# Expert scores computed inside the query projection, with keys that come transposed

## The diff under test

The scores stage is gone, and its products stand in the projection's stage. The keys are handed in transposed, so that one DMA brings them as they are used. After the fourth weight row group of block n, TensorE multiplies the scores of block n - 1 into the other halves of that block's banks; those of the last block follow the last projection product. ScalarE copies the scores out. SyncE loads the first four table chunks into the ring as soon as the projection has read its last block there. The expert-input stage takes the split `h` that the projection has left in place, and its table splits use the other half of that buffer.

```diff
-    def pe(self, pe):
+    def pe(self, pe, beside=None):
...
                 last.then_inc(self.used, 1)
+                if beside is not None:
+                    beside(n, k)
...
-def stage_scores(K, S, l, q, s, keys, keys_t):
+def stage_queries(K, S, l, q, s, keys_t, norm_at):
...
+        def place(n, r):
+            return K.ps[:, product.banks(n) + r // 2, SEQ + (r % 2) * P:SEQ + (r % 2 + 1) * P]
...
+            for n, (_, c0, width, _) in enumerate(blocks):
+                product.load(sp, n, source[:, c0:c0 + width].rearrange("(k p) n -> p k n", p=P))
+                if n == 1:
+                    sp.dma_start(keys_t, K.i["peer_keys_2"][l]).then_inc(keys_loaded, 16)
+            sp.wait_ge(product.w_low, KD * 3)
+            for c in range(SLOTS):
+                sp.dma_start(K.ring[:, c * D:(c + 1) * D],
+                             K.i["peer_u_2"][l, c].rearrange("p k e -> p (k e)")).then_inc(table_loaded, 16)
+            sp.wait_ge(table_loaded, 16 * SLOTS)
...
+            def scores_out(n):
+                act.wait_ge(s_ready, n + 1)
+                b0 = product.banks(n)
+                src = K.ps[:, b0:b0 + 4, SEQ:].rearrange("p (t a) c -> p t a c", t=TT)
+                dst = s[:, :, 4 * n:4 * n + 4].rearrange("p t (a b) k -> p t a (b k)", a=2)
+                for t in range(TT):
+                    ins = nc.scalar.copy(dst[:, t], src[:, t])
+                ins.then_inc(s_out, 1)
+
+            def beside(n):
+                if n >= 2:
+                    scores_out(n - 2)
+
+            norm.act(act)
+            product.act(act, beside)
+            for n in (2, 3):
+                scores_out(n)
+            act.wait_ge(s_out, 4)
...
+            def scores(n):
+                pe.wait_ge(product.proj_out, n + 1)
+                for t in range(TT):
+                    for j in range(4):
+                        last = nc.tensor.matmul(place(n, 4 * t + j), q[:, 4 * n + j, t * P:(t + 1) * P],
+                                                keys_t[:, 4 * n + j], start=True, stop=True)
                 last.then_inc(s_ready, 1)
+
+            def beside(n, k):
+                if n == 1 and k == 3:
+                    pe.wait_ge(keys_loaded, 16)
+                if n >= 1 and k == 3:
+                    scores(n - 1)
+
+            norm.pe(pe)
+            product.pe(pe, beside)
+            scores(3)
...
-        u_t = K.split[:, 0:4 * D].rearrange("p (b w k e) -> p b w k e", b=2, w=2, k=KD)
-        h = K.split[:, 4 * D:].rearrange("p (w k t) -> p w k t", w=2, k=KD)
+        u_t = K.split[:, 4 * D:].rearrange("p (b w k e) -> p b w k e", b=2, w=2, k=KD)
+        h = K.split[:, 0:4 * D].rearrange("p (w k t) -> p w k t", w=2, k=KD)
...
-            pipeline(sp, 0, NKEYS, SLOTS, load)
+            for s in range(SLOTS):
+                sp.sem_inc(u_loaded[s], 16)
+            pipeline(sp, SLOTS, NKEYS, SLOTS, load, straight=False)
...
-            pe.wait_ge(h_ready, 1)
...
-            nc.scalar.copy(h[:, 0], K.h_t[:]).then_inc(h_high, 1)
...
-            dve.wait_ge(h_high, 1)
-            nc.vector.tensor_tensor(h[:, 1], K.h_t[:], h[:, 0].bitcast(F32), ALU.subtract).then_inc(h_ready, 1)
...
+    inputs["peer_keys_2"] = _np.asarray(inputs["peer_keys_2"]).transpose(0, 4, 1, 2, 3).reshape(DEPTH, P, HP, NKEYS)
```

More of the change, by code:

```diff
@@ L1747, in lru_mixer @@
     stage_lru(K, S, L)
-def stage_scores(K, S, l, q, s, keys, keys_t):
+def stage_queries(K, S, l, q, s, keys_t, norm_at):
     nc = K.nc
+    blocks = [("cols", n * 512, 512, q[:, 4 * n:4 * n + 4]) for n in range(4)]
     with S.open() as (block, sem):
-        loaded, kt_ready, kt_out, s_ready, s_out = (sem("loaded"), sem("kt_ready"), sem("kt_out"),
-                                                    sem("s_ready"), sem("s_out"))
+        norm = NormTranspose(K, sem, Area(K.arena, norm_at))
+        chain, keys_loaded, table_loaded = sem("chain"), sem("keys_loaded"), sem("table_loaded")
+        s_ready, s_out = sem("s_ready"), sem("s_out")
+        product = SplitProducts(K, sem, blocks)
+        source = K.i["peer_w_q_2"][l]
+        def place(n, r):
+            return K.ps[:, product.banks(n) + r // 2, SEQ + (r % 2) * P:SEQ + (r % 2 + 1) * P]
@@ L1759, in _ @@
         @block.sync
         def _(sp):
-            sp.dma_start(keys, K.i["peer_keys_2"][l].rearrange("h w k d -> k (h w) d")).then_inc(loaded, 16)
+            for n, (_, c0, width, _) in enumerate(blocks):
[6 more added lines that the diff above has]
+                             K.i["peer_u_2"][l, c].rearrange("p k e -> p (k e)")).then_inc(table_loaded, 16)
@@ new lines, in _ @@
+            sp.wait_ge(table_loaded, 16 * SLOTS)
+        @block.scalar
+        def _(act):
+            def scores_out(n):
[14 more added lines that the diff above has]
+            act.wait_ge(s_out, 4)
@@ L1763, in _ @@
         @block.tensor
         def _(pe):
[L1765 to L1773, removed]
-                last.then_inc(s_ready, 1)
+            def scores(n):
[4 more added lines that the diff above has]
+                                                keys_t[:, 4 * n + j], start=True, stop=True)
+                last.then_inc(s_ready, 1)
@@ L1776, in _ @@
+            def beside(n, k):
[6 more added lines that the diff above has]
+            scores(3)
         @block.vector
         def _(dve):
-            dve.wait_ge(kt_ready, 1)
-            nc.vector.tensor_copy(keys_t.rearrange("p n k -> p (n k)"),
-                                  K.ps[:, 0:4].rearrange("p b n -> p (b n)")).then_inc(kt_out, 1)
@@ L1781, in _ @@
[L1781 to L1786, removed]
+            norm.dve_norm(dve, Link(dve, chain))
+            norm.dve_scale(dve, K.gain[:, 1], K.shift[:, 1], product.h_ready)
+            product.dve(dve)
 def pipeline(engine, first, last, unroll, body, straight=True):
@@ L1912, in stage_expert_inputs @@
         u = K.ring[:].rearrange("p (s k e) -> p s k e", s=SLOTS, k=KD)
-        u_t = K.split[:, 0:4 * D].rearrange("p (b w k e) -> p b w k e", b=2, w=2, k=KD)
-        h = K.split[:, 4 * D:].rearrange("p (w k t) -> p w k t", w=2, k=KD)
+        u_t = K.split[:, 4 * D:].rearrange("p (b w k e) -> p b w k e", b=2, w=2, k=KD)
+        h = K.split[:, 0:4 * D].rearrange("p (w k t) -> p w k t", w=2, k=KD)
         u_loaded = [sem(f"u_loaded{n}") for n in range(SLOTS)]
-        chain, h_high, h_ready = sem("chain"), sem("h_high"), sem("h_ready")
+        chain = sem("chain")
         ut_high, ut_low = sem("ut_high"), sem("ut_low")
@@ L1926, in load @@
             def load(n, s, early):
-                if not early:
-                    sp.wait_ge(ut_low, n - (SLOTS - 1))
+                sp.wait_ge(ut_low, n - (SLOTS - 1))
                 sp.dma_start(u[:, s].rearrange("p k e -> p (k e)"),
                              table[bass.ds(n, 1)].rearrange("a p k e -> p (a k e)")).then_inc(u_loaded[s], 16)
-                if not early:
-                    store(n - SLOTS, s)
+                store(n - SLOTS, s)
             def store(n, s):
@@ L2250, in retrieval @@
     q = area.take(HP, SEQ)
-    keys = area.take(HP, P)
     keys_t = area.take(HP, P)
     s = Area(K.arena, SCORES_AT).take(TT, HP, NKEYS)
-    blocks = [("cols", n * 512, 512, q[:, 4 * n:4 * n + 4]) for n in range(4)]
-    stage_projection(K, S, K.gain[:, 1], K.shift[:, 1], K.i["peer_w_q_2"][l], blocks, area.at)
-    stage_scores(K, S, l, q, s, keys, keys_t)
+    stage_queries(K, S, l, q, s, keys_t, area.at)
     stage_expert_inputs(K, S, l, s)
```

## The program it belongs to

```
def peer_ffn(h, w_q, sub_keys, u_tab, v_tab):
    q = (h @ w_q).reshape(B, S, PEER_HEADS, 2, PEER_DQ // 2)
    scores = jnp.einsum('bshpd,hpkd->bshpk', q, sub_keys)
    s1, i1 = lax.top_k(scores[..., 0, :], PEER_TOPK)
    s2, i2 = lax.top_k(scores[..., 1, :], PEER_TOPK)
    ...                       # the 16 best sums of s1 and s2 give ids and gates
    act = gelu(einsum('thkd,td->thk', u_tab[ids], h))
    return einsum('thk,thkd->td', gate * act, v_tab[ids])

for i in range(2):
    ...                       # modulation and a mixer
    h = rms_norm(x, norm_g[i, 1]) * (1.0 + sc2) + sh2
    x = x + g2 * peer_ffn(h, peer_w_q[i], peer_keys[i], peer_u[i], peer_v[i])
```

## The kernel as it stood

| what | value |
|---|---|
| time, median of 3 runs | 2864.71 us (2859.34 to 2865.49) |
| profiled execution | 2864.54 us, span 2862.8 us |
| TensorE matmul busy | 2486.0 us (87%) |
| VectorE / ScalarE busy | 1885.8 us (66%) / 1203.6 us (42%) |
| expert-input matmuls, high part (L1958) | 4096 of 286 ns, 20.0 us idle ahead of them |
| expert-input matmuls, low part (L1962) | 2048 of 283 ns, 0.0 us idle ahead of them |
| ScalarE cast of 512 columns (L238, from the ring) | 600 ns |
| ScalarE cast of a table chunk (L1993) | 1041 ns |

### Profiler output for the unedited kernel

The page is one execution under the profiler, slowest core; times in us unless marked ns, Lnnn a source line. Parts: engine busy times, 40 slices in busy tenths (PEclk is TensorE's granted clock), DMA queues, the critical chain, the costliest instruction groups (busy, mean ns, idle before and its releaser), DMA issues. The chain is left out here.

```text
span 2862.8 us, 45532 instructions
## 1 busy us (share of the span) xinstructions
PE 2486.0 (87%) x15092; PEld 2074.3 (72%) x15092; DVE 1885.8 (66%) x3336; ACT 1203.6 (42%) x1854; POOL 338.3 (12%) x298
## 2 busy tenths in 40 slices
PE   6977897588596789999889999577799998899997
PEld 6634843377244789998878888475799998788886
DVE  5653564255773478878966777555488879777666
ACT  4321422044321344465544544253244565554454
POOL 0000000000320000000033443010000000044333
PEclk9987998689898899999999999797899999999999
DMA  6331642354452367765467777622277664477775
GB/s 184 131 118 59 190 140 88 89 183 141 147 177 94 105 197 228 227 219 166 132 212 242 240 241 242 179 89 88 95 228 228 218 219 144 144 239 242 242 240 175
DMA packets 278073, 498.23 MB, mean 174 GB/s; under 512 B 70088, under 2 KB 146120, under 8 KB 277984
## 3 DMA queue, kind: packets, MB, share of 16 engines
q1 hardware_dynamic: 264928, 494.93, 54.2%
q10 hardware_dynamic: 13056, 2.15, 0.5%
HBM read 462.35 MB, written 34.65 MB: 174 GB/s over the span
## 5 line engine op out<-in xcount | busy, mean ns | idle before, releaser
L2238 PE MATMUL psum<-split_operands 128*128 128x512 f32 x3072 | 701.7, 391 | 13.4 <-ACT split_operands L2196 13.4
L2238 PEld LDWEIGHTS psum<-split_operands 128*128 128x128 f32 x3072 | 580.1, 189 | 134.5 <-ACT split_operands L2196 13.7
L1958 PE MATMUL psum<-split_operands 128*128 128x256 f32 x4096 | 542.5, 286 | 20.0 <-ACT split_operands L1993 19.9
L1958 PEld LDWEIGHTS psum<-split_operands 128*128 128x128 f32 x4096 | 511.5, 193 | 24.1 <-issue 10.1
L2209 DVE TENSOR_TENSOR split_operands<-weights_ring,split_operands 128x1024 fp32r<-128x1024 f32 x256 | 316.9, 1238 | 209.6 <-ACT split_operands L2196 209.6
L2183 POOL TENSOR_TENSOR arena<-arena,residual_gates 128x256 f32 (+1 forms) x256 | 284.3, 1111 | 1269.6 <-DMA residual_gates<-expert_activations 1269.6
L2196 ACT CAST split_operands<-weights_ring 128x1024 fp32r<-128x1024 f32 x256 | 269.4, 1052 | 350.2 <-PE psum L2238 347.4
L2036 DVE TENSOR_TENSOR split_operands<-weights_ring,split_operands 128x1024 fp32r<-128x1024 f32 x256 | 313.1, 1223 | 108.9 <-ACT split_operands L1993 108.5
L257 PE MATMUL psum<-split_operands 128*128 128x256 f32 x2304 | 290.3, 290 | 42.4 <-DVE split_operands L280 42.4
L257 PEld LDWEIGHTS psum<-split_operands 128*128 128x128 f32 x2304 | 288.4, 199 | 45.2 <-DVE split_operands L287 42.7
L1962 PE MATMUL psum<-split_operands 128*128 128x256 f32 x2048 | 287.4, 283 | 0.0
(11 more groups left out here) (303 smaller groups left out, 2393.3 us busy)
## 6 DMA issues: line engine op xcount, KB each, us to landing
weights_ring<-in_peer_u_dram SPq DMA_DIRECT2D x256, 512.0 KB, 3.7
weights_ring<-in_peer_v_dram SPq DMA_DIRECT2D x256, 512.0 KB, 4.4
weights_ring<-in_w_ada_dram SPq DMA_DIRECT2D x48, 1024.0 KB, 5.2
expert_activations<-residual_gates SPq DMA_DIRECT2D x256, 128.0 KB, 2.0
residual_gates<-expert_activations SPq DMA_DIRECT2D x256, 128.0 KB, 4.0
weights_ring<-in_w_in_dram SPq DMA_DIRECT2D x6, 2048.0 KB, 8.0
weights_ring<-in_hg_w_in_dram SPq DMA_DIRECT2D x5, 2048.0 KB, 7.9
arena<-in_hg_w_in_dram SPq DMA_DIRECT2D x5, 2048.0 KB, 7.9
```

The costliest lines, as they stand in the source:

```text
L1958: nc.tensor.matmul(K.ps[:, 4 + b, 0:SEQ], u_t[:, b, 0, k], h[:, wh, k], start=(k == 0 and wh == 0), stop=False)
L2238: last = nc.tensor.matmul(K.ps[:, 4 + 2 * t + half], g[:, s, w, t * P:(t + 1) * P], vs[:, b, wv, half * 512:(half + 1) * 512], start=(star ...
```

## A guess before measuring

TensorE bounds both sides of a serial stretch that loses 24.9 and 25.8 us; less 5.4 us a layer, net 39.9 us, 41 with some first-group time back. Forecast 2824 us, between 2817 and 2832.

## On the chip

Faster: a run takes 1.6% less time than it did.

The changed kernel takes 2820.16 us (median; 2819.32 to 2820.65), the kernel before 2865.1 us beside it. The ratio is 0.9844, with a 95% interval of 0.9825 to 0.9862, so 44.9 us came off. The profiled execution has a span of 2818.8 us, 44.0 us less than before.

The account below looks back on a forecast made before the run.

Parts of the forecast that it names:

- The path: Last projected copy to first expert product: all on the path, falling from 30.9 and 31.9 us to 6.0 us.
- the eight products: Score products of the last block, left in the stretch after the change: 1.8 us.
- ScalarE's two copies: Copies of 512 columns left in the stretch after the change: 2 x 0.60 us.
- The counter-cost: Three groups of score products among projection products on a full TensorE: 3 x 1.8 = 5.4 us a layer lost.
- The mis-sized term: First expert group, 1.66 us slower than later ones after a long idle: some returns, raising 39.9 to 41 us.
- The way to the other side: Score products' waits lower TensorE's clock for each projection's rest, doubling some 23 us a layer: about 2870 us; slower 0.02.

## Afterwards

### Why the prediction was right

The main cause of the gain is that the wait for the keys, their transposes and the copy of them left a serial stretch on which TensorE had nothing else to do. With that part alone (the keys handed in transposed and loaded during the projection) the kernel took 2837.7 us, 28.5 us under the 2866.2 us of the kernel before; the whole change gave 44.9 us. The transposes did not become faster: the keys' layout is changed where the inputs are prepared, and no longer on the chip.

The traced rows of both layers account for 41.6 us. Of these the keys gave 28.1 us, the expert stage's earlier first product 8.6 us, and a faster first group of expert products 1.6 us. Moving the score products and their copies into the projection's stage gave only 2.5 us: some 6.6 us a layer left the stretch, and 5.3 us came into the projection. This 2.5 is read from the rows; no run made the move alone. Less than 1 us is left.

- **The path.** The prediction took the time from the last projected copy to the first expert product for wholly on the path, with TensorE full on either side. That held: TensorE was busy 48.12 of 48.20 us in the projection before and 53.44 of 53.50 after, and between them the stretch fell from 30.88 to 6.06 us in layer 0 and from 31.85 to 6.05 us in layer 1. The prediction had 6.0 us, summed from the durations of the copy, eight products, ScalarE's copies, a stage's end and a cast. That it hit to a tenth is partly luck: the eight products took 2.05 us and not 1.8, and ScalarE's two copies, priced like its casts from the ring, 1.07 us and not 1.2.
- **The counter-cost.** The three groups of score products among the projection's were charged with 5.4 us a layer; the projection grew by 5.35 and 5.31 us. It is almost the same price that they have behind the projection: with all four groups there TensorE took 7.31 us for them in layer 0, where the changed kernel has 5.32 us more of TensorE work in the projection and 2.05 us behind it, and the kernel took 2819.2 us, against 2820.2. So it is no gain that the products stand beside the projection's. TensorE has no gap there that a product could fill. What the move brings is that ScalarE copies out three of the four groups while TensorE works, and it does so as well when all products stand behind.
- **The start of the expert stage.** From the stage's start to its first product it fell from 4.93 to 1.10 us in layer 0 and from 5.84 to 1.10 in layer 1. Two chains ran beside each other there: a chunk's load and cast, and the split of h. With only the first chunks' loads put back to the stage's start the kernel took 2830.9 us, with only the split of h put back 2830.5 us: each by itself gives back some 10 us, though both together were worth 3.83 and 4.74 us plus the 1.6 us that the first group gained in layer 0. From the stage's start to the first product were 4.78 us (layer 0) and 4.89 (layer 1) with the loads put back, 4.27 and 4.28 with the split put back, and 4.93 and 5.84 with both. So to keep the split alone would have brought that product 0.15 and 0.95 us forward, and to load the chunks early alone 0.66 and 1.56 us, of 3.83 and 4.74.
- **The mis-sized term.** Before, the first group of expert products took 3.74 us, 1.66 us more than later ones, at a granted clock of 0.50; the prediction let about 1 us of that come back in all. 1.6 us came back, all of it in layer 0, where the first group took 2.18 us; in layer 1 it still took 3.69. No run shows why it came in one layer and not in the other, so that part of the hit is luck.
- **What the prediction could not see.** The traced rows account for 41.6 us, close to the 41 it forecast. The span fell by 44.0. The other 2.4 us lie outside those rows and were not forecast. The start of layer 0's projection shows how much executions differ there: over six traces it lies between 921.7 and 927.0 us, with the same code ahead of it.
- **The way to the other side** was that the score products' waits would drop TensorE's clock for the rest of the projection. The granted clock there was 0.96 before and after in layer 0, and 0.94 before and 0.95 after in layer 1, so it did not come.

### What to carry to other kernels

Look for the serial stretch between two stages that fill the same engine, and sum it row by row: that sum gave 6.0 us and 6.06 and 6.05 were measured, though single terms were off by up to 0.25 us. Work that goes from there to a full engine costs there what it cost before, so count only the waits, the copies and the work that vanish. Where two chains start a stage side by side, take both away: one alone would have brought the first product at most 1.6 us forward here, both together 3.8 and 4.7.

### What the runs showed of the hardware

The first expert products came after the same idle of TensorE, 2.71 to 2.73 us, and yet at either clock. The busy times by stretch of the changed kernel, layer 0 and then layer 1, the idle end and the first group in each; the granted clock is the number behind the GpSimd column:

```profile
993.65:996.30 2.65, 0.00 (x0) 0.00 (x0) 1.04 (x6) 2.13 (x4) 0.15 (x1) 1.00 0.00 0
996.30:998.60 2.30, 2.26 (x19) 2.26 (x20) 2.30 (x9) 2.22 (x2) 0.00 (x0) 1.00 0.01 4
...
2016.80:2019.40 2.60, 0.00 (x0) 0.00 (x0) 1.00 (x6) 2.09 (x4) 0.14 (x1) 1.00 0.00 0
2019.40:2023.10 3.70, 3.62 (x17) 3.62 (x18) 3.70 (x11) 2.26 (x3) 0.00 (x0) 0.54 0.25 79
```

In layer 0 the group ran at a granted clock of 1.00, which is 2.4 GHz. In layer 1 the clock fell to 1.2 GHz only after the group had begun, and it was 0.54 over the group (0.82 from 2019.4 to 2019.6 us, with the group begun at 2019.48, and 0.50 right behind). With all products behind the projection it was the other way round: the first group took 3.21 us in layer 0, at 0.62, and 2.18 us in layer 1, at 1.00. In layer 0 the granted clock was still 1.00 from 996.0 to 996.5 us, with the group begun at 996.05, and 0.50 from 997.0 us on. After longer idle, 5.9 to 6.5 us with the table loads or the split of h put back to the stage's start, each of the four first groups took 3.78 us, at 0.50. The Trainium skill's "TensorE: Matmul & The Clock Gate", Part 1 on the clock gate, says that the number of slow matmuls, with which a kernel's work begins before the clock rises, is "run-variable": one kernel had 6, 11 or 14 of them. These traces agree in so far as the same code has a slow first group or not (3.69 and 2.18 us), here after an idle and between two layers of one run. For a forecast, then, the 1.0 to 1.5 us behind an idle of 2.7 us cannot be told beforehand here: they came in two of four cases. Behind 5.9 us and more the slow group came in all eight.
